# Order of GpSimd's masks, clears and decayed scores between the heads of a gated delta-rule block

## What was changed

In GpSimd's program, `level(h + 1, 0)`, the mask that opens the next head, moves from behind `clear(h + 1, 1)` and `attend(h)` to directly behind `level(h, 6)`, ahead of the clear and of its wait. `attend(h)` moves from the end of head h to behind `level(h + 1, 1)`, inside the next head; for the last head it stays at the end. No other engine's program changes, and no instruction is added or removed.

```diff
             for h in range(HEADS):
                 more = h < HEADS - 1
                 level(h, 1)
+                if h:
+                    attend(h - 1)
                 level(h, 2)
                 if more:
                     if h:
@@
                 decayed_keys(h)
                 level(h, 6)
                 if more:
+                    level(h + 1, 0)
                     if h:
                         pool.wait_ge(*S["solved"].at(8 * h))
                     clear(h + 1, 1, S["y_clear"])
-                attend(h)
-                if more:
-                    level(h + 1, 0)
+            attend(HEADS - 1)
```

## The computation

```python
def gated_delta_chunked(q, k, v, beta, g, s0):
    incl, strict = tri_masks()
    q, k, v, beta, g = map(to_chunks, (q, k, v, beta, g))
    gc = jnp.cumsum(g, axis=-1)
    decay = jnp.exp(jnp.where(incl, gc[..., :, None] - gc[..., None, :], -jnp.inf))
    kk = jnp.einsum("nbhid,nbhjd->nbhij", k, k)
    a_mat = jnp.where(strict, beta[..., :, None] * kk * decay, 0.0) + jnp.eye(CHUNK, dtype=kk.dtype)
    rhs = jnp.concatenate([v * beta[..., None], k * (beta * jnp.exp(gc))[..., None]], axis=-1)
    sol = lax.linalg.triangular_solve(a_mat, rhs, left_side=True, lower=True, unit_diagonal=True)
    dv = v.shape[-1]
    u, w = sol[..., :dv], sol[..., dv:]
    qk = jnp.einsum("nbhid,nbhjd->nbhij", q, k) * decay
    q_dec = q * jnp.exp(gc)[..., None]
    k_dec = k * jnp.exp(gc[..., -1:] - gc)[..., None]
    a_last = jnp.exp(gc[..., -1])

    def step(s, xs):
        qd, kd, u_c, w_c, qk_c, al = xs
        v_new = u_c - jnp.einsum("bhck,bhkv->bhcv", w_c, s)
        o = jnp.einsum("bhck,bhkv->bhcv", qd, s) + jnp.einsum("bhij,bhjv->bhiv", qk_c, v_new)
        s = s * al[..., None, None] + jnp.einsum("bhck,bhcv->bhkv", kd, v_new)
        return s, o
```

## The kernel as it stood

| what | value |
|---|---|
| time, median of 3 runs | 2298.44 us (2298.42 to 2298.65) |
| profiled execution: its own time, its span | 2298.17 us, 2296.4 us |
| TensorE (PE) busy, share of the span | 2095.5 us, 91% |
| VectorE (DVE) busy | 487.0 us, 21% |
| ScalarE (ACT) busy | 337.8 us, 15% |
| GpSimd (POOL) busy | 217.2 us, 9% |
| one head of the mixer, 443 to 475 us | PE 29.64, DVE 18.50, ACT 10.07, POOL 19.66 us busy of 32.00 |
| granted TensorE clock in that stretch | 1.00 of full speed |

### One profiled run, no edit

The page is one execution under the profiler, slowest core; times in us unless marked ns, Lnnn a source line. Parts: engine busy times, 40 slices in busy tenths (PEclk is TensorE's granted clock), DMA queues, the critical chain, the costliest instruction groups (busy, mean ns, idle before and its releaser), DMA issues. The chain is left out here.

```text
span 2296.4 us, 28746 instructions
## 1 busy us (share of the span) xinstructions
PE 2095.5 (91%) x12466; PEld 1301.6 (57%) x12466; DVE 487.0 (21%) x1066; ACT 337.8 (15%) x741; POOL 217.2 (9%) x228
## 2 busy tenths in 40 slices
PE   5999799998999987899999879998999899989896
PEld 3755576666888855788887663333333333333433
DVE  1554255552211113200011230010100000000102
ACT  3312233321100023200002220000000000000001
POOL 0110666730000000000000000000000000000000
PEclk8999999999999996999999979999999999999998
DMA  9222555567333341223441029999899989998893
GB/s 402 76 73 82 198 198 185 203 231 292 140 143 141 135 173 37 74 110 119 175 183 56 0 99 386 402 420 428 347 402 423 428 351 401 424 428 368 330 382 148
DMA packets 40908, 550.85 MB, mean 240 GB/s; under 512 B 4560, under 2 KB 6736, under 8 KB 6992
## 3 DMA queue, kind: packets, MB, share of 16 engines
q1 hardware_dynamic: 40784, 549.02, 58.9%
HBM read 547.96 MB, written 1.05 MB: 239 GB/s over the span
## 5 line engine op out<-in xcount | busy, mean ns | idle before, releaser
L1244 PE MATMUL ps<-arena,ring 128*128 128x256 f32 x1408 | 317.7, 383 | 8.1 <-ACT arena L435 8.1
L1244 PEld LDWEIGHTS ps<-arena,ring 128*128 128x128 f32 x1408 | 270.2, 192 | 49.1 <-issue 8.8
L2019 PE MATMUL ps<-ring,arena 128*64 128x512 f32 (+1 forms) x608 | 248.8, 566 | 0.0
L2018 PE MATMUL ps<-ring,arena 128*64 128x512 f32 (+1 forms) x544 | 218.8, 560 | 20.4 <-DMA ring<-weights 19.7
L2018 PE MATMUL ps<-arena 128*64 128x512 f32 (+1 forms) x480 | 190.2, 552 | 10.6 <-DMA arena<-weights 7.4
L591 PE MATMUL ps<-arena,ring 128*128 128x256 f32 (+1 forms) x512 | 170.9, 491 | 0.0
L2019 PE MATMUL ps<-arena 128*64 128x512 f32 (+1 forms) x416 | 161.0, 542 | 0.0
L1257 PE MATMUL ps<-arena,ring 128*128 128x256 f32 x704 | 158.7, 378 | 0.0
L2018 PEld LDWEIGHTS ps<-ring,arena 128*64 128x64 f32 x544 | 75.1, 142 | 145.3 <-issue 135.1
L496 PE MATMUL ps<-arena,ring 128*128 128x256 f32 x640 | 144.9, 389 | 9.2 <-ACT arena L435 4.1
L2052 PE MATMUL ps<-arena 128*64 128x512 f32 (+1 forms) x656 | 134.0, 610 | 13.8 <-issue 8.2
(11 more groups left out here) (311 smaller groups left out, 2283.9 us busy)
## 6 DMA issues: line engine op xcount, KB each, us to landing
ring<-weights SPq DMA_DIRECT2D x178, 2048.0 KB, 12.3
arena<-weights SPq DMA_DIRECT2D x76, 2048.0 KB, 19.8
ring<-weights SPq DMA_DIRECT2D x6, 1024.0 KB, 5.1
arena<-tokens SPq DMA_DIRECT2D x1, 2048.0 KB, 19.4
arena<-consts SPq DMA_DIRECT2D x1, 1572.0 KB, 14.3
ring<-weights SPq DMA_DIRECT2D x1, 1536.0 KB, 6.5
arena<-params SPq DMA_DIRECT2D x1, 1410.0 KB, 10.9
arena<-tokens SPq DMA_DIRECT2D x1, 1024.0 KB, 31.9
```

What stands on the lines that cost most here:

```text
L1244: mm = nc.tensor.matmul(core.ps[:, f % banks, half * T:(half + 1) * T], tile[:, k, j * P:(j + 1) * P], rhs[:, k], start=(k == 0), stop=(k ...
L2018: first = mm(bank[0:64, 0:t.cols], tokens[:, k], wa[:, k], start=(k == 0), stop=(k == KT - 1))
L2019: last = mm(bank[64:128, 0:t.cols], tokens[:, k], wb[:, k], start=(k == 0), stop=(k == KT - 1))
```

## Expected

The prediction took TensorE, waiting at head seams for GpSimd's opening mask, as the bound: 2298.4 - 6.5 (seven seams) - 0.5 (last head) = 2291.4 us, between 2288.0 and 2295.5 us; faster 0.83, within 0.2% 0.14, slower 0.03.

## On the chip

New time over old: 0.9956, so close to no change.

| | before | changed |
|---|---|---|
| median of 5 runs each, side by side | 2298.44 us (2297.16 to 2300.51) | 2287.88 us (2286.05 to 2291.36) |
| ratio changed / before, 95% interval | | 0.9956 (0.9942 to 0.9970) |
| profiled execution: its time, its span | 2298.17 us, 2296.4 us | 2286.62 us, 2284.6 us |

The changed kernel is faster by 0.44% (0.30% to 0.58%), about 10 us (6.9 to 13.3 us). The direction and the main cause were as forecast; the gain was half as large again as the 7.0 us of the sum.

A forecast was written before the change was run, and what follows sets the result against it.

The forecast's parts named there:

- the 7.0 us of the sum: Whole kernel: 6.5 us from seven seams plus 0.5 us at the last head, off 2298.4 us.
- The opening mask and the second mask fit into GpSimd's idle time: GpSimd between heads: opening mask (1.24 us) drops into the 1.35 us wait, second into 3.82 us idle; scores keep their start.
- 0.93 us at each of seven seams, 6.5 us: Seams between heads: TensorE's transposes start right behind the condition tile, saving its 0.93 us wait for the opening mask.
- the 9.5 us of waiting for this mask in eight heads: TensorE's total wait for the mask: 6.5 us at seven seams, the other 3 us in the untouched first head.
- Up to 0.5 us more at the last head: Seam into the last head: no decay product keeps TensorE busy there, so up to 0.5 us may come on top.
- Nothing more from the shorter addition at the other seams: Six seams: VectorE's 1.70 us second opening addition may shorten, but TensorE is busy through the decay product; no further gain.
- Other engines held up behind the moved passes: Clears and factor products held behind VectorE's opening additions: 7 us more, 2305 us; smaller hold about 2297 us; slower 0.03.
- A sum of waits alone, 7.0 us, with everything else only shifted: Whole kernel: gain is the seam waits, 6.5 and 0.5 us; the rest of each head and later stages only shift.

## Afterwards

### Why the prediction was right in direction and main cause and short in size

The main cause of the gain is the one forecast: TensorE no longer waits at the seam between two heads for the mask that opens the next. In the kernel before, GpSimd made this mask behind the decayed scores, for which it sat idle 3.82 us, and TensorE waited 0.93 us at six of seven seams. With the mask moved, the transposes of that mask follow TensorE's work before them, the last tile of the modulation product (the condition tile), without a wait. Each of the six full heads (the second to the seventh), from its transposes to the next head's, takes 31.03 to 31.07 us; it was 32.02 to 32.04 us in five of them before. With the mask moved alone, the scores left where they were, the kernel took 2287.52 us, as fast as with the whole change (2287.88 us, before 2298.44). With one more GpSimd pass ahead of the mask in the kernel before, the wait grew to 1.73 us, and the kernel took 2307.95 us.

Point by point:

- **The opening mask and the second mask fit into GpSimd's idle time** ahead of the scores: right. The scores did not start later; they start 0.16 us behind the start of the condition tile, and did at 0.17 us before. Of the orders tried, only mask before scores matters: with the clear put ahead of the mask again the ratio was 0.9956, the same as with the whole change.
- **0.93 us at each of seven seams, 6.5 us**: nearly right, by chance. The six full seams gave 1.00 us each: the transposes now start 0.07 us ahead of the end that the profile gives the condition tile (435.34 and 435.41 us), which the idle time of 0.93 us does not count. The seam into the second head had a wait of only 0.29 us, not 0.93; the 9.5 us of waiting for this mask in eight heads had been split by assumption where the single rows could be read. Together about 6 x 1.00 + 0.3 = 6.3 us.
- **Up to 0.5 us more at the last head**: right in kind, a little more in size. There VectorE's second opening addition, which adds the mask to a cleared tile, does bound TensorE; from its transposes to the first L934, the matmuls that need this addition, it was 4.80 us before (477.19 to 481.99) and is 4.22 us now (466.37 to 470.59), 0.58 us less. In sum the seams give 6.9 us, and 7.0 were forecast.
- **Nothing more from the shorter addition at the other seams**: it is now 1.34 us at such a seam, from 1.70, yet TensorE is busy until 440.53 us with the decay product, while ScalarE's copy that follows the addition ends at 439.74. With only the third mask moved away from that addition, it shortened by 0.13 us and the head did not (ratio 0.9998); with the opening mask early it took 1.45, 1.43 or 1.34 us in three kernels, and the heads were equally long.
- **Other engines held up behind the moved passes**, the way to a slower kernel: did not happen. The clear behind the opening masks took 1.17 us instead of 1.93, and the addition became shorter. What was held up was GpSimd itself, its first factor product with 1.79 us (L1037, at 437.36) instead of 1.04; behind it GpSimd still had 1.54 us of waiting for TensorE, so it held up nothing that shows.
- **A sum of waits alone, 7.0 us, with everything else only shifted**: this is the step that failed. It held TensorE's speed fixed, and put at nothing what a drop of the clock costs. The gain was 10 us, 0.44% (0.30% to 0.58%), so about 3 us are missing, though the lower end of the interval, 6.9 us, would do without them. What the runs show in their place is TensorE's clock. In the profile of the kernel before, the granted clock fell to 0.50, 1.2 GHz, behind one seam (382 to 385.4 us), and this head took 33.57 us instead of 32.03; the changed kernel has no such stretch in these heads. That is 1.5 of the 3 us. With the wait lengthened from 0.93 to 1.73 us the clock fell behind three seams in six, 2.6 to 2.8 us each, and the kernel took 9.9 us more than before where the waits themselves add 5.5. With the waits filled by matmuls whose results nothing reads, all else as before, such stretches were gone from these six heads, and the kernels became faster although they did more: by 0.15% (0.06% to 0.25%), or 3.4 us, at the original wait, and by 0.34% at the lengthened one. 6.9 + 3.4 = 10.3 us agrees with the measured gain. But the 3.4 us have an interval of 1.4 to 5.7 us, and the profiles place only 1.5 of them in the six heads; that the rest too is the clock is likely and not shown.

The Trainium skill, TensorE: Matmul & The Clock Gate, section "A second HAM failure mode: psum-queue depth-cycling", says that a TensorE which goes idle for short times between groups of matmuls can swing between half and full clock, and lose throughput by it; the stretches here, at 0.50 behind waits of 0.93 and 1.73 us and gone from the six full heads when those were filled, agree.

What stays open: each kernel has one profile only, so how often the clock fell behind a seam in the timed runs of the kernel before is not known by count. Nor is it known why the last head had a half-clock stretch in both filled kernels (477.3 to 484.1 us and 486.6 to 490 us), behind a filled seam, and a short one in the kernel with only the third mask moved, and none in the profiles of the kernel before and of the changed one; in the filled kernels that head was 3.4 and 2.0 us longer than before, of which 1.2 and 1.1 us were a wait for weights. Half-clock stretches at the opening of the mixer (252 to 262 us before, 240 to 247 and 254 to 257 us in the changed kernel) and in the stages behind it fall differently in each profile; the profiled executions differ by 11.8 us of span, 1.3 of it already ahead of the first head's transposes, which the change can't reach, and 1.7 more in the first head, which ran at half clock longer. Runs of one kernel differ by a few microseconds as well, and no cause is claimed for it.

### What to carry to other kernels

Look at a helper engine's order where it waits for something late, and put ahead of that wait whatever the main engine wants next; which of several early places it gets is then of little weight. Where TensorE is nearly full, read the length of equal stages one by one instead of only their mean: a stage that is longer than its sisters at a granted clock of 0.50 hints that the short waits cost more than their own length, here about 10 us for 7. Split a total of waits by the single rows before multiplying one of them by the number of stages.

### What was not expected of the hardware

- Waits of TensorE of only 0.93 us, one in each 32 us beside some shorter ones, go with drops of its clock to half, in 2 of 12 heads of two kernels, and filling them with useless matmuls made the kernel 0.15% faster. At waits of 1.73 us it was three of six heads, 35.5 us instead of 32.83. Where the waits were gone or filled it was none of 30.
- VectorE's addition from two tiles in SBUF took 1.69 us where GpSimd's mask product ran at its start, 1.34 us where it met copies and a factor product, and 1.12 us in the last head of the changed kernel, where GpSimd was idle. The addition with one operand in PSUM took 1.07 to 1.12 us whatever GpSimd did. The Trainium skill, GPSIMD Engine Reference, section "Specifications", says that GpSimd shares its SBUF interfaces with VectorE and that the two contend when a VectorE instruction has two SBUF inputs; the trace agrees, with these numbers. They follow one measure: in five kernels the addition lasted 0.94 to 0.98 us longer than what GpSimd still had to go on its mask or clears when the addition began (0.73, 0.61, 0.47, 0.47 and 0.39 us, for 1.70, 1.55, 1.45, 1.43 and 1.34 us), as if it first waited for them; that it waits is inferred from these sums. It would also explain why moving the third mask away shortened the addition to 1.55 us only: the clears that took its place had 0.61 us to go.
